# The values of the memory attention as two halves of columns, with the output chain of each half on its own

## The edit

GEMMS has mv0 and mv1, 8 pieces of 256 columns each, in the place of mv with 512. mv0 has heads 0 and 2, the first of each side, and mv1 has heads 1 and 3. Each is evicted by itself, MPV and moT exist once for each half and take head h of each side, and mo0's pieces 0 and 1 wait for moT 0, its pieces 2 and 3 for moT 1. The steps are put in a new order, and five of the seven constants are gone. The memory's own tiles, in whose place later weights are loaded, come free with the pieces of mv1.

```diff
          "vf": (512, KD, 2), "uq": (768, 3, 1), "uk": (512, CKV, 2), "uv": (512, CKV, 2), "mk": (512, KD, 2),
-         "mv": (512, KD, 2), "wof": (1024, PAIRS, 1), "mq": (512, KD, 2)}
+         "mv0": (256, KD, 4), "mv1": (256, KD, 4), "wof": (1024, PAIRS, 1), "mq": (512, KD, 2)}
 
...
     GEMMS[f"gate{_j}"] = GEMMS[f"up{_j}"] = (SIDES * _w, KD, 1)
-TOKEN_GEMMS = ("ckvf", "kf0", "kf1", "vf", "uk", "uv", "mk", "mv")
+TOKEN_GEMMS = ("ckvf", "kf0", "kf1", "vf", "uk", "uv", "mk", "mv0", "mv1")
 MEM_SLABS = 2
...
            "mk": [(("mk", u), ("DVE",)) for u in range(H_MEM // 2)],
-           "mv": [(("mv", m), ("DVE" if m else "ACT",)) for m in range(NM)],
+           "mv0": [(("mv", m, 0), ("DVE" if m else "ACT",)) for m in range(NM)],
+           "mv1": [(("mv", m, 1), ("DVE" if m else "ACT",)) for m in range(NM)],
            "wof": [(("wof",), ("DVE",))], "mq": [(("mq",), ("DVE",))]}
...
 STEPS += take("wom0") + gemm("wom1", 2) + take("wom1") + [("hT", 0, 0)] + gemm("mk", 5, 6) + [("hT", 0, 1)] + gemm("mk", 6) + take("mk")
-STEPS += gemm("mq", 0, 4) + [("h sum", 0)] + gemm("mq", 4) + take("mq") + gemm("mv", 0, 2) + [("mqT",)]
-STEPS += gemm("mv", 2, 3) + [("MS",)] + gemm("mv", 3, 6) + [("MPT",)] + gemm("mv", 6) + take("mv")
-STEPS += [("constant", 1, 3), ("MPV",), ("constant", 2, 2), ("moT",), ("constant", 3, 2)]
-STEPS += gemm("mo0") + take("mo0") + gemm("mo1", 0, 2) + [("hT", 1, 0)] + gemm("mo1", 2) + take("mo1")
+STEPS += gemm("mq", 0, 4) + [("h sum", 0)] + gemm("mq", 4) + take("mq") + gemm("mv0", 0, 3) + [("mqT",)]
+STEPS += gemm("mv0", 3, 5) + [("MS",)] + gemm("mv0", 5) + take("mv0") + gemm("mv1", 0, 3) + [("MPT",)] + gemm("mv1", 3, 5)
+STEPS += [("MPV", 0)] + gemm("mv1", 5, 7) + [("moT", 0)] + gemm("mv1", 7) + take("mv1") + gemm("mo0", 0, 2) + [("MPV", 1)]
+STEPS += gemm("mo1", 0, 2) + [("moT", 1), ("constant", 1, 2)] + gemm("mo0", 2) + take("mo0") + gemm("mo1", 2, 3) + [("hT", 1, 0)]
+STEPS += gemm("mo1", 3) + take("mo1")
 for _j in range(len(FF_GROUPS)):
...
         if name in TOKEN_GEMMS:
-            return {"ckvf": 12 * CKVF, "kf0": 6 * SEQ, "kf1": 6 * SEQ, "mk": 12 * MEM, "mv": 6 * HALF}.get(name, 12 * HALF)
+            return {"ckvf": 12 * CKVF, "kf0": 6 * SEQ, "kf1": 6 * SEQ, "mk": 12 * MEM, "mv0": 6 * MEM, "mv1": 6 * MEM}.get(name, 12 * HALF)
         return 2 * width
...
 GAINS = sum(GAIN_NAMES.values())
-GAIN_OF = {"ckvf": "mix", "vf": "mix", "kf0": "mix", "kf1": "mix", "uk": "ckv", "uv": "ckv", "mk": "memkv", "mv": "memkv"}
+GAIN_OF = {"ckvf": "mix", "vf": "mix", "kf0": "mix", "kf1": "mix", "uk": "ckv", "uv": "ckv", "mk": "memkv", "mv0": "memkv", "mv1": "memkv"}
 
...
 LATE += [("mla values", i, ("PV", MLA, 1, 1)) for i in range(2)]
-LATE += [("mem", i, ("gemm", "mv", 2 * i + 1)) for i in range(4)]
+LATE += [("mem", i, ("gemm", "mv1", 2 * i + 1)) for i in range(4)]
 LATE += [("halves", i, ("gemm", *PIECES[HELD_LAST[i]])) for i in range(SPLIT)]
...
                 elif what == "mem":
-                    sp.wait_ge(*released[NUMBER[("mv", 2 * i + 1)]])
+                    sp.wait_ge(*released[NUMBER[("mv1", 2 * i + 1)]])
                 elif what == "halves":
...
                                            scale=st(C_RSTD + t)).then_inc(read(("uv", t), "ACT"), 1)
-                    elif name == "mv":
-                        src = full(("mv", 0))
+                    elif name in ("mv0", "mv1"):
+                        h = int(name[2:])
+                        src = full(("mv", 0, h))
                         act.wait_ge(mem_rstd, 1)
-                        act.activation(mv[:, 0, :], src[:, :], ACT.Copy,
-                                       scale=st(M_RSTD)).then_inc(read(("mv", 0), "ACT"), 1)
+                        act.activation(mv[:, 0, h * 256:(h + 1) * 256], src[:, 0:256], ACT.Copy,
+                                       scale=st(M_RSTD)).then_inc(read(("mv", 0, h), "ACT"), 1)
                     elif name[:4] == "gate":
...
                     src = full(step)
-                    act.activation(mo_t[:, :, :], src[:, 0:256].rearrange("p (h n) -> p h n", h=2),
-                                   ACT.Copy).then_inc(read(step, "ACT"), 1)
+                    act.activation(mo_t[:, step[1], :], src[:, 0:P], ACT.Copy).then_inc(read(step, "ACT"), 1)
                 elif kind == "ffT":
...
                                               ALU.mult).then_inc(read(("mk", u), "DVE"), 1)
-                    elif name == "mv":
-                        src = full(("mv", 1))
+                    elif name in ("mv0", "mv1"):
+                        h = int(name[2:])
+                        src = full(("mv", 1, h))
                         dve.wait_ge(mem_rstd, 1)
-                        dve.tensor_scalar(mv[:, 1, :], src[:, :], st(M_RSTD + 1), None,
-                                          ALU.mult).then_inc(read(("mv", 1), "DVE"), 1)
+                        dve.tensor_scalar(mv[:, 1, h * 256:(h + 1) * 256], src[:, 0:256], st(M_RSTD + 1), None,
+                                          ALU.mult).then_inc(read(("mv", 1, h), "DVE"), 1)
                     elif name == "wof":
...
                 elif kind == "MPV":
-                    c = slice(2 * PAIRS, 2 * PAIRS + 2)
-                    dve.wait_ge(*taken(("MS",), "ACT"))
-                    link(dve.reciprocal(row_inv[:, c], row_sum[:, c]))
-                    src = full(step)
-                    dve.tensor_tensor(mo_nat[:, :].rearrange("p (h n) -> p h n", h=2),
-                                      src[:, 0:256].rearrange("p (h n) -> p h n", h=2),
-                                      row_inv[:, c].unsqueeze(2).to_broadcast([P, 2, MEM_HD]),
+                    h = step[1]
+                    if h == 0:
+                        c = slice(2 * PAIRS, 2 * PAIRS + 2)
+                        dve.wait_ge(*taken(("MS",), "ACT"))
+                        link(dve.reciprocal(row_inv[:, c], row_sum[:, c]))
+                    src = full(step)
+                    dve.tensor_scalar(mo_nat[:, h * P:(h + 1) * P], src[:, 0:P], row_inv[:, 2 * PAIRS + h:2 * PAIRS + h + 1], None,
                                       ALU.mult).then_inc(read(step, "DVE"), 1)
...
                 keys = [key for key, _ in RESULTS[name]]
-                if name in ("ckvf", "vf", "uv", "mv"):
-                    src = {"ckvf": xt, "vf": xt, "uv": ckv_t, "mv": mem_t}[name]
+                if name in ("ckvf", "vf", "uv", "mv0", "mv1"):
+                    src = {"ckvf": xt, "vf": xt, "uv": ckv_t, "mv0": mem_t, "mv1": mem_t}[name]
                     for t, key in enumerate(keys):
...
                         pe.wait_ge(*taken(("ckvT", i), "DVE"))
-                    elif i % 4 == 0 and name in ("mk", "mv"):
+                    elif i % 4 == 0 and name in ("mk", "mv0", "mv1"):
                         pe.wait_ge(mem_lo, i // 4 + 1)
...
                         pe.wait_ge(*taken(("hT", int(name == "gate0"), i // 4), "DVE"))
-                    elif i == 0 and name == "mo0":
-                        pe.wait_ge(*taken(("moT",), "ACT"))
+                    elif i % 2 == 0 and name == "mo0":
+                        pe.wait_ge(*taken(("moT", i // 2), "ACT"))
                     elif i % 8 == 0 and name == "down0":
...
                     pe.wait_ge(*taken(("MPT",), "ACT"))
+                    h = step[1]
                     for m in range(NM):
-                        pe.wait_ge(*taken(("mv", m), "DVE" if m else "ACT"))
-                    for h in range(2):
-                        for m in range(NM):
-                            for s in range(SIDES):
-                                ss = slice(s * OWN, (s + 1) * OWN)
-                                head = 2 * s + h
-                                mm = pe.matmul(dst[ss, h * P:(h + 1) * P], probs_t[:, 0, 2 * h + m, ss],
-                                               mv[:, m, head * P:(head + 1) * P], start=m == 0, stop=m == NM - 1,
-                                               skip_group_check=True)
+                        pe.wait_ge(*taken(("mv", m, h), "DVE" if m else "ACT"))
+                        for s in range(SIDES):
+                            ss = slice(s * OWN, (s + 1) * OWN)
+                            c = h * 256 + s * P
+                            mm = pe.matmul(dst[ss, 0:P], probs_t[:, 0, 2 * h + m, ss], mv[:, m, c:c + P], start=m == 0,
+                                           stop=m == NM - 1, skip_group_check=True)
                     mm.then_inc(full(step), 1)
...
                     dst = claim(step)
-                    pe.wait_ge(*taken(("MPV",), "DVE"))
-                    transposes(dst, [mo_nat[:, h * P:(h + 1) * P] for h in range(2)]).then_inc(full(step), 1)
+                    h = step[1]
+                    pe.wait_ge(*taken(("MPV", h), "DVE"))
+                    transposes(dst, [mo_nat[:, h * P:(h + 1) * P]]).then_inc(full(step), 1)
                 elif kind == "ffT":
...
```

(2 more changed lines are left out.)

## The program it belongs to

```python
def _memory_cross_attention(xn, mem, mem_g, w_mq, w_mkv, w_mo):
    b, s, _ = xn.shape
    m = mem.shape[1]
    q = (xn @ w_mq).reshape(b, s, H_MEM, MEM_HD)
    kv = (_rmsnorm(mem, mem_g) @ w_mkv).reshape(b, m, H_MEM, 2 * MEM_HD)
    k, v = kv[..., :MEM_HD], kv[..., MEM_HD:]
    sc = jnp.einsum('bqhd,bmhd->bhqm', q, k).astype(jnp.float32) * (MEM_HD ** -0.5)
    p = jax.nn.softmax(sc, axis=-1).astype(v.dtype)
    o = jnp.einsum('bhqm,bmhd->bqhd', p, v).reshape(b, s, MEM_WIDTH)
    return o @ w_mo

# in reference(): the token mixer, then
h = h + _memory_cross_attention(_rmsnorm(h, mem_q_norm_g[l]), mem, mem_kv_norm_g[l], w_mq[l], w_mkv[l], w_mo[l])
h = h + _swiglu(_rmsnorm(h, ffn_norm_g[l]), w_gate[l], w_up[l], w_down[l])
return _rmsnorm(h, final_norm_g)
```

## Baseline

| | us |
|---|---|
| device time, median of 2 runs | 245.1 (244.38 to 245.82) |
| the profiled execution, its own time | 242.66 |
| its span on the slowest core (core 6; the eight: 234.4 to 241.1) | 241.1 |
| TensorE products busy | 222.9 (92%) |
| VectorE busy | 85.7 (36%) |
| ScalarE busy | 75.9 (31%) |
| chain that ended last: share of TensorE | 87% |
| TensorE busy in the window from 200 to 220 us | 20.00 (loads: 337 GB/s) |

### Profiler output for the unedited kernel

One profiled execution on the slowest core, in us unless ns is written; L12 is line 12 of the kernel. 1 busy time (PEld: TensorE's weight loads), 2 busy tenths in 40 slices (PEclk: granted clock), 3 DMA queues, 4 the chain that ended last, 5 costly groups with the idle time before them and its releaser, 6 DMA issues.

```text
span 241.1 us, 4462 instructions; the slowest of 8 cores (234.4 to 241.1 us)
## 1 busy us (share of the span) xinstructions
PE 222.9 (92%) x1435; PEld 148.4 (62%) x1435; DVE 85.7 (36%) x167; ACT 75.9 (31%) x159; POOL 21.6 (9%) x53
## 2 busy tenths in 40 slices
PE   7299989959999999998999999999999999999990
PEld 2099967838658677886637978776533333456660
DVE  0279572252626375763526346321110100010102
ACT  2379571223346167522325324132103010000000
POOL 2040004740111000000200030000000000000000
PEclk9869995879999999999999999999999999999997
DMA  6999995205999956893679899999999999999901
GB/s 149 239 350 223 319 308 195 87 1 160 297 300 351 362 169 245 302 327 118 230 249 292 267 293 302 326 334 340 334 295 341 285 345 341 331 317 356 333 21 46
DMA packets 18726, 63.17 MB, mean 262 GB/s; under 512 B 2336, under 2 KB 2336, under 8 KB 18704
## 3 DMA queue, kind: packets, MB, share of 16 engines
q1 hardware_dynamic: 17792, 60.73, 77.5%
q10 hardware_dynamic: 512, 1.20, 2.1%
q0 software_dynamic: 400, 0.96, 1.7%
HBM read 62.62 MB, written 0.26 MB: 261 GB/s over the span
## 4 chain that ended last, share of the span: by engine, by line
PE 87%; DMA 3%; DVE 3%; issue 2%; ACT 2%; POOLq 0%; ACTq 0%; DVEq 0%
PE bank L1194 34%; PE bank L1186 14%; PE bank L1187 12%; PE bank L1188 12%; PE bank L1201 4%; DMA x_raw<-in_xt 3%; PE bank L1427 2%; PE bank L1387 2%; PE bank L1208 1%; PE bank L1398 1%; PE bank L1364 1%; PE bank L1394 1%; PE bank L1447 1%; DVE acc L949 1%; PE bank L1300 0%
## 5 line engine op out<-in xcount | busy, mean ns | idle before, releaser
L910 DVE SCALAR_TENSOR_TENSOR w_halves<-w_raw,gains,w_halves 128x512 fp32r<-128x512 f32 (+2 forms) x46 | 28.0, 616 | 22.8 <-ACT w_halves L698 22.7
L698 ACT ACTIVATE w_halves<-w_raw,gains 128x512 fp32r<-128x512 f32 (+2 forms) x46 | 27.6, 610 | 23.5 <-PE bank L1188 20.1
L1186 PE MATMUL bank<-w_halves,xt 128*128 128x296 f32 (+1 forms) x64 | 23.5, 367 | 4.3 <-DVE w_halves L910 4.3
L1188 PE MATMUL bank<-w_halves,xt 128*128 128x296 f32 (+1 forms) x64 | 22.9, 358 | 0.0
L1187 PE MATMUL bank<-w_halves,xt 128*128 128x296 f32 (+1 forms) x64 | 22.9, 358 | 0.0
L595 POOL TENSOR_TENSOR stat<-stat,neg_half 128x1 f32<-128x1 f32 (+3 forms) x9 | 6.8, 754 | 176.9 <-DVE stat L1154 93.6
L1186 PEld LDWEIGHTS bank<-w_halves,xt 128*128 128x128 f32 x64 | 13.0, 203 | 7.2 <-issue 6.0
L1194 PE MATMUL bank<-w_raw,h_t 128*64 128x512 f32 (+2 forms) x84 | 17.1, 526 | 0.0
L1186 PE MATMUL bank<-xt,w_halves 128*128 128x512 f32 x32 | 14.6, 455 | 0.0
L1036 DVE SCALAR_TENSOR_TENSOR hidden<-bank,stat,silu 128x512 f32<-128x512 f32 (+1 forms) x3 | 2.1, 707 | 32.8 <-PE bank L1194 32.8
L1187 PEld LDWEIGHTS bank<-w_halves,xt 128*128 128x128 f32 x64 | 13.0, 204 | 1.2
(11 more groups left out here) (252 smaller groups left out, 389.1 us busy)
## 6 DMA issues: line engine op xcount, KB each, us to landing
w_raw<-in_w SPq DMA_DIRECT2D x47, 512.0 KB, 8.4
late_x<-in_w SPq DMA_DIRECT2D x22, 512.0 KB, 8.3
w_raw<-in_w SPq DMA_DIRECT2D x13, 384.0 KB, 13.0
late_halves<-in_w SPq DMA_DIRECT2D x7, 512.0 KB, 12.6
late_mem<-in_w SPq DMA_DIRECT2D x6, 512.0 KB, 14.5
late_vm<-in_w SPq DMA_DIRECT2D x4, 512.0 KB, 11.0
w_raw<-in_w SPq DMA_DIRECT2D x4, 296.0 KB, 10.0
x_raw<-in_xt ACTq DMA_DIRECT2D x2, 512.0 KB, 10.0
```

The source lines that it names most:

```text
L698: act.activation(halves(n)[0], raw(n), ACT.Copy, scale=gains[:, g:g + 1]).then_inc(w_hi, 1)
L910: dve.scalar_tensor_tensor(lo, raw(n), gains[:, g:g + 1], hi.bitcast(F32), ALU.mult, ALU.subtract).then_inc(w_lo, 1)
L1186: pe.matmul(dst, lhs[0], rhs[0], start=first, stop=False, skip_group_check=True)
L1188: return pe.matmul(dst, lhs[1], rhs[0], start=False, stop=last, skip_group_check=True)
```

## Forecast, written ahead of the run

TensorE was taken to bound the kernel around the change, waiting there for its output chain. 2.56 - 0.5 - 0.4 - 0.3 = 1.4 us gained, less 0.2 us for loads, gave 243.9 us from 245.1, range 242.3 to 245.6.

## On the chip

New time over old: 1.0061, so slower.

The changed kernel takes 245.49 us (median of 43 runs), the kernel before 243.85 us (median of 42 runs beside them). The ratio of the two is 1.0061, 95% interval 1.004 to 1.0082: about 1.5 us slower, where 243.9 against 245.1 us, 1.2 us faster, had been forecast. The ratio leaves out the slow executions, ten of the changed kernel's 43; the slowest of them, at 275.65 us, had a lower TensorE clock on one die.

What follows compares the result with a forecast made beforehand.

Steps and rivals of the forecast that it cites:

- its own output chain: From the last product of the values to the first with mo_t: 4.08 us, 2.56 of them on evictions of mv, mo_nat, mo_t.
- waits filled with constants: TensorE's time for the evictions, filled with products that compute nothing: most of 2.56 us can go under other products.
- the narrower products: Products of the values at 256 columns: 96 starts of 0.12 us instead of 48 of 0.23, costing 0.5 us.
- two constants that stay and a switch: Two constants kept, with the switch back to fp32r products after MPV: about 0.4 us in all given back.
- waits behind the residual add: First half's residual add has one mo1 piece beside it instead of two; h transposes and first gate piece wait about 0.3 us.
- the loads are some 5 us ahead at the end: At the kernel's end, remaining weights load by about 230 us while TensorE is busy to about 235.5 us.
- the queue's backlog: Memory slots come free up to 7 us later, but the load queue had work waiting; 0.2 us taken off the gain.
- The way to a slower kernel: Second half's weight splits queue on ScalarE and VectorE behind the softmax; products wait two or three times about 0.9 us: 246.2 us.

## Review

### Why the prediction was wrong

**The main cause.** The changed kernel is slower because weights of the last stage land later. Two releases of load memory came late. The first half of the values frees none of mem_t's memory, since the second half reads mem_t again; and the second half's own weights, whose memory the next load takes, are split only behind the softmax, where SyncE waits 3.4 us in one piece. The four loads from there on are issued 5 to 7 us later, the load queue runs dry (188 GB/s against 341 in 4 us), and the last slab lands 81.9 us after the first product of the values instead of 78.6. In down1 TensorE waits for slab after slab: the down stage takes 21.25 us instead of 19.42 (medians of eight cores). With the pieces of the two halves run in turns and all else as in the changed kernel, TensorE's stage kept its 20.94 us, the down stage was back at 19.42 and the time at 0.9995 of before; with only four loads held back in the kernel before, that kernel took 1.0079 of its time. How the 3.3 us divide between the two releases isn't shown: no run took away the wait for the splits alone. With the pieces in turns that wait stayed at 3.4 us, and 1.3 us of the lag stayed too.

**What bounds the kernel where the change acts.** The prediction said: TensorE, and there its own output chain, 2.56 us of it filled with constants. Right: the constants' share fell by 2.10 us.

**The sum for TensorE.** It said 1.4 us would be won: 2.56 us of waits filled with constants, less 0.5 for the narrower products, 0.4 for two constants that stay and a switch, and 0.3 for waits behind the residual add. 0.38 us was won (21.32 to 20.94 us, the same on every core). The constants came out about as said: 2.56 less 0.4 is 2.16 us, and their share fell by 2.10. Two terms were too small. The 0.5 us are what 96 starts of 0.12 us against 48 of 0.23 give, but the values' products grew by 0.95 us: behind MPV, which now stands among them, the first takes 0.32 us and not 0.12, behind the last of them TensorE waits 0.12 us for mo_t, and the rest is small change around the steps between them. The wait for the residual add and the next normalized rows was put at 0.3 us; the steps to the residual's transposes and to the first gate product grew by 0.32 and 0.48 us, 0.8 in all, since one piece of mo1 stands between them where there were two, and mo0 and mo1 with their waits grew by 0.95.

**The step that turned the sign.** It said that the loads are some 5 us ahead at the end, that a later release of the memory's slots would be taken up by the queue's backlog, and took 0.2 us off. The 5 us were the end of the loads (about 230, which was right: 231.2) against the end of TensorE's work (235.5). The right partner is the start of the last slab's own products, 233.75 us, which leaves 2.5 us on that core. It left 0.6 and 0.7 us on two others of the same execution, and on a fourth TensorE already waited for a load, and its down stage took 20.22 us. A lag of 3.3 us is more than any core had. The backlog was there too, but it had to bridge 5 us without an issue behind a stretch in which issues had already come later, and didn't. The mechanism was named in one clause and never multiplied out: 341 - 188 GB/s over 4 us and 339 - 230 over the next 4 are 1.05 MB, which at 330 GB/s is 3.2 us, about the lag that was measured.

**The way to a slower kernel.** It named splits of weights that queue behind the softmax, and products that wait for them two or three times by 0.9 us. The first half of this happened: between two splits lies a pause of 3.4 us. The products didn't wait: every core has the same 20.94 us up to the gate, with the products of the values 0.12 us apart. What waited was the issue of a load into the memory of the weights to be split, and with it all loads behind.

**The time.** 243.9 us against 245.1 was forecast, a ratio of 0.995; 1.0061 was measured. That 245.49 us lies within the range of 242.3 to 245.6 us is luck: the 245.1 us were the median of two executions, and 42 gave 243.85. The chance of 0.95 for a change within 2% fits.

### What to carry to other kernels

A transfer stream that runs at full rate for the rest of the kernel is a second critical path. Here what wasn't moved in a gap was still missing 60 us later, so the slack to compare with a delay is, for each transfer, the start of its consumer less its landing, on every core. When an operand is read in two passes instead of one, its memory comes free in the last pass; look at what is waiting for that memory before counting what the new order saves. Weights that are split before use give back their load memory at the split, so a split that moves behind a softmax also moves a load. Running the passes in turns kept the order of the output chain and most of the loads' lead.

### What the runs showed of the hardware

A load that waits for its memory holds back all loads behind it, as SyncE takes its instructions in order: 5 us without an issue, and the rate fell to 188 GB/s. The Trainium skill, DMA: Bandwidth & Descriptors, section Anatomy of one DMA — SWDGE (gpsimd) path, says that DMA engines don't wait on semaphores and that the wait happens on the issuing sequencer before dispatch; this case's traces agree: the 3.4 us of waiting are SyncE's, and the DMA share falls to 0.67 in the changed kernel's window behind them and to 0.51 in the kernel with four loads held back.

The lag was not made up, for there was little spare rate to catch up with: 3.3 us behind at slab gate2 2, which lands 31 us after the first product of the values, between 2.1 and 3.6 us at the slabs behind it, and 3.3 us at the last one, while both kernels load at 300 to 350 GB/s (windows of 4 us, medians over the cores). The same page, section Specifications, states about 358 GB/s as the limit of HBM for one core; over windows of 20 us the rows here stay below it (337 GB/s before, 323 after), and only short stretches show more (365 in a slice of 6.1 us).

The stage lengths of TensorE repeat to 0.01 us on all eight cores, while its start varies by 7 us between the cores. A change of 0.38 us that the times can't resolve is plain in the stage.
